# First layer of two feed-forward nets in products of 512 and 256 columns, and other fillers around the last expert quad

### What does this kernel compute?

```python
D_MODEL = 1024
SEQ = 256
N_GROUPS = 4
EXPERTS_PER_GROUP = 8
EXPERT_FF = 256
D_FF = 4 * D_MODEL

def squared_relu_mlp(x, w_up, w_down):
    h = jax.nn.relu(x @ w_up)
    return (h * h) @ w_down

def second_block(...):
    ...
        x = x + y
        x = x + squared_relu_mlp(rms_norm_2(x, norm_mlp[i]), mlp_w_up[i], mlp_w_down[i])
    ...

def hierarchical_moe(...):
    ...
    for gi in range(N_GROUPS):
        hid = (jax.nn.silu(jnp.einsum("td,edf->tef", t, expert_w_gate[gi]))
               * jnp.einsum("td,edf->tef", t, expert_w_up[gi]))
        hid = hid * combine[:, gi, :, None].astype(hid.dtype)
        y = y + jnp.einsum("tef,efd->td", hid, expert_w_down[gi])
    return y.reshape(b, l, d)
```

### Which lines change?

`up` now takes low and high activations as one operand of 2x256 columns (`both_parts`). One product of 512 columns adds high weight by low activation into the first half of a bank and high by high into the second; one product of 256 columns adds low weight by high activation to the first half. A block of 128 features has a bank of its own. ScalarE copies the half with the small sums out, VectorE adds the other half, and one instruction does ReLU and square. The first two blocks of each net (`first_pair`) are computed as before. Each fp32 call of `keep_going` shows as two products in the trace. The calls ahead of the last quad go from 44 to 22; 9 are put behind its up products and 12 behind its transposition.

```diff
--- before.py
+++ after.py
@@ -289,13 +289,18 @@
 
     taken["arena"] = 0
     hidH, hidL = [parts(n, "arena", c, 2 * 4 * SEQ).rearrange("p (a c t) -> p a c t", a=2, c=4) for n, c in (("hidden_hi", 0), ("hidden_lo", 2048))]
-    xTL = cube(parts("xT_lo", "X1", NT * D, KD * SEQ), KD)
+    low_and_high = nc.alloc_sbuf_tensor_at("xT_lo_hi", [P, 2, (placed["xT"] - placed["X1"]) // 4 - NT * D], F32R, offset=placed["X1"] + 4 * NT * D)[:, :, 0:KD * SEQ]
+    xTL, xTH = cube(low_and_high[:, 0, :], KD), cube(low_and_high[:, 1, :], KD)
     whi = cube(parts("w_hi", "arena", 6144, 2 * UNIT), 2)
     o_hi = [parts(f"att_o_hi{i}", n, c, HALF_U) for i, (n, c) in enumerate((("X1", 0), ("X2", 0), ("params", 2 * D), ("arena", 4096)))]
     relu_t = cube(arena[:, 18304:18304 + 2 * 512], 2)
     pool_hi = parts("pool_hi", "arena", 16384 - KD * FF, KD * FF)
     turned_x = cube(arena[:, 14336:14336 + 2 * SEQ], 2)
-    xTH = cube(parts("xT_hi", "xT", 0, KD * SEQ), KD)
+
+    def both_parts(k):
+
+        return low_and_high[:, :, k * SEQ:(k + 1) * SEQ]
+
 
     gates = X1[:, :, :].rearrange("p (t b) d -> p t b d", t=NT)
     wba = cube(sm(KD * 8), KD)
@@ -1250,12 +1255,14 @@
                     flag = pe.value_load(ovi[0:1, 0:1], min_val=0, max_val=1)
                 if last_one:
                     scatter(s_, order[n - 1], False, False)
-                    keep_going(44, 5, P // 2)
+                    keep_going(22, 5, P // 2)
                 if q < SPILLED:
                     up_quad(s_, q)
                 if q == SPILL_QUAD and s_ is None:
                     up_spill()
-                if n and not last_one:
+                if last_one:
+                    keep_going(9, 5, P // 2)
+                elif n:
                     y_copied(s_, order[n - 1])
                 if q == 0 and s_ is None:
                     carry(1, range(4))
@@ -1269,6 +1276,8 @@
                 if n and not last_one:
                     scatter(s_, order[n - 1], n == 1 and s_ is not None, False)
                 turn_hidden(s_, q)
+                if last_one:
+                    keep_going(12, 5, P // 2)
                 if q == 0 and s_ is None:
                     gathered(None, SECOND + 1)
                     gathered(None, SECOND + 2)
@@ -1441,19 +1450,18 @@
                         last = mm(B[0][:, c * SEQ:(c + 1) * SEQ], feature(w_hi, k, c), xTL[:, k, 0:SEQ], start=False, stop=(k == KD - 1 and c == 1))
                 last.then_inc(S("up"), 1)
 
-            def up(q, j, jj=0, wait=True):
+            def up(q, j, jj=0):
                 w_hi, w_lo = ready(q, jj)
                 if q == 0:
                     first_pair(w_hi, w_lo)
                 for pr in range(1 if q == 0 else 0, 2):
-                    if wait:
-                        pe.wait_ge(S("relu"), jj * 4 + (16 * m + 2 * j + pr - 3))
-                    for cc in range(2):
-                        c = 2 * pr + cc
+                    if j > 1 or (j, pr) == (1, 1):
+                        pe.wait_ge(S("square_steps"), jj * 12 + (3 * (16 * m + 2 * j + pr - 2) + 1))
+                    for c in (2 * pr, 2 * pr + 1):
                         for k in range(KD):
-                            for w_, x_, n in ((w_hi, xTH, 0), (w_hi, xTL, 1), (w_lo, xTH, 2)):
-                                last = mm(B[4 + (2 * j + pr) % 4][:, cc * SEQ:(cc + 1) * SEQ], w_[:, k * 512 + c * P:k * 512 + (c + 1) * P], x_[:, k, 0:SEQ],
-                                          start=(k == 0 and n == 0), stop=(k == KD - 1 and n == 2))
+                            at = slice(k * 512 + c * P, k * 512 + (c + 1) * P)
+                            mm(cube(B[4 + c], 2), w_hi[:, at], both_parts(k), start=(k == 0), stop=False)
+                            last = mm(B[4 + c][:, 0:SEQ], w_lo[:, at], xTH[:, k, 0:SEQ], start=False, stop=(k == KD - 1))
                     last.then_inc(S("up"), 1)
 
             def down(q, j, jj=0, first=False, final=False):
@@ -1468,8 +1476,8 @@
                     if final or n == 3:
                         last.then_inc(S("mlp_down"), 1)
 
-            up(0, 0, wait=False)
-            up(1, 1, wait=False)
+            up(0, 0)
+            up(1, 1)
             down(2, 0, first=True)
             with pe.Fori(0, 3) as jj:
                 up(3, 2, jj)
@@ -1482,7 +1490,7 @@
         mlp(0)
 
         pe.wait_ge(S("bands_in"), 16)
-        pe.wait_ge(S("relu"), 16)
+        pe.wait_ge(S("square_steps"), 3 * 15 + 1)
         pe.wait_ge(S("pool_in"), 1)
         def from_first(c):
 
@@ -1894,25 +1902,27 @@
             for i in range(NT):
                 mean_square(1 + 2 * m, i, "res", NT + 5 * m + i + 1).then_inc(S("ms"), 1)
 
-            def relu(j, jj=0):
+            def small_sums(j, jj=0):
                 for pr in range(2):
                     n = 16 * m + 2 * j + pr
                     sc.wait_ge(S("up"), jj * 4 + (n + 1))
                     if n >= 2:
                         sc.wait_ge(S("squared"), jj * 4 + (n - 1))
-                    bank = B[0] if (j, pr) == (0, 0) else B[4 + (2 * j + pr) % 4]
-                    act(relu_t[:, pr, :], bank, ACT.Relu).then_inc(S("relu"), 1)
-
-            relu(0)
+                    for cc in range(2):
+                        half = slice(cc * SEQ, (cc + 1) * SEQ)
+                        last = act(relu_t[:, pr, half], B[0][:, half] if (j, pr) == (0, 0) else B[4 + 2 * pr + cc][:, 0:SEQ], ACT.Copy)
+                    last.then_inc(S("small_out"), 1)
+
+            small_sums(0)
             split_hi(m, 2)
-            relu(1)
+            small_sums(1)
             split_hi(m, 3)
             with sc.Fori(0, 3) as jj:
                 split_hi(m, 4, jj)
-                relu(2, jj)
+                small_sums(2, jj)
                 split_hi(m, 5, jj)
                 split_hi(m, 6, jj)
-                relu(3, jj)
+                small_sums(3, jj)
                 split_hi(m, 7, jj)
 
         for q in range(2):
@@ -2645,14 +2655,21 @@
                 for pr in range(2):
                     hs = slice(2 * pr, 2 * pr + 2)
                     r_ = cube(relu_t[:, pr, :], 2)
-                    dve.wait_ge(S("relu"), jj * 4 + (16 * m + 2 * j + pr + 1))
-                    steps = jj * 8 + 2 * (16 * m + 2 * j + pr)
-                    tt(r_, r_, r_, ALU.mult).then_inc(S("square_steps"), 1)
+                    dve.wait_ge(S("small_out"), jj * 4 + (16 * m + 2 * j + pr + 1))
+                    steps = jj * 12 + 3 * (16 * m + 2 * j + pr)
+                    if (j, pr) == (0, 0):
+                        dve.nop().then_inc(S("square_steps"), 1)
+                    else:
+                        for cc in range(2):
+                            last = tt(r_[:, cc, :], r_[:, cc, :], B[4 + 2 * pr + cc][:, SEQ:2 * SEQ], ALU.add)
+                        last.then_inc(S("square_steps"), 1)
                     dve.wait_ge(S("square_steps"), steps + 1)
+                    stt(r_, r_, 0.0, r_, ALU.max, ALU.mult).then_inc(S("square_steps"), 1)
+                    dve.wait_ge(S("square_steps"), steps + 2)
                     if wait and pr == 0:
                         dve.wait_ge(S("mlp_down"), jj * 2 + (11 * m + j - 1))
                     nc.vector.tensor_copy(hidH[:, j % 2, hs, :], r_).then_inc(S("square_steps"), 1)
-                    dve.wait_ge(S("square_steps"), steps + 2)
+                    dve.wait_ge(S("square_steps"), steps + 3)
                     tt(hidL[:, j % 2, hs, :], r_, f32(hidH[:, j % 2, hs, :]), ALU.subtract).then_inc(S("squared"), 1)
 
             square(0, wait=False)
```

### What did one profiled run look like?

The page is one execution under the profiler, slowest core; times in us unless marked ns, Lnnn a source line. Parts: engine busy times, 40 slices in busy tenths (PEclk is TensorE's granted clock), DMA queues, the critical chain, the costliest instruction groups (busy, mean ns, idle before and its releaser), DMA issues.

```text
span 1010.5 us, 15264 instructions
## 1 busy us (share of the span) xinstructions
PE 954.0 (94%) x6451; PEld 761.6 (75%) x6451; DVE 549.7 (54%) x844; ACT 386.7 (38%) x493; POOL 30.7 (3%) x49
## 2 busy tenths in 40 slices
PE   8999989999998998497999999999999999999997
PEld 7998886677775434142568888999999899999995
DVE  5885473996674102010087667564466685565564
ACT  4554502773252111010066445433443454433341
POOL 1400100003000000000000000000000000000000
PEclk9999999999999999798999999999999999999999
DMA  9824330445789999999996523454454444554421
GB/s 328 255 97 167 125 129 1 159 175 210 290 333 359 420 420 419 421 419 419 368 337 246 199 85 115 175 208 170 170 212 158 166 167 168 202 212 167 166 83 42
DMA packets 66700, 226.37 MB, mean 224 GB/s; under 512 B 4032, under 2 KB 5344, under 8 KB 54224
## 3 DMA queue, kind: packets, MB, share of 16 engines
q1 hardware_dynamic: 64784, 220.20, 57.5%
q0 software_dynamic: 1632, 5.26, 1.7%
q10 hardware_dynamic: 224, 0.07, 0.0%
HBM read 224.46 MB, written 1.05 MB: 223 GB/s over the span
## 4 chain that ended last, share of the span: by engine, by line
PE 80%; DVE 9%; DMA 6%; ACT 3%; issue 2%; SPq 0%; DVEq 0%; ACTq 0%
PE bank L1455 17%; PE bank L1466 16%; PE bank L1177 5%; PE bank L724 5%; PE bank L1319 4%; PE bank L741 2%; PE bank L1046 2%; PE bank L1088 2%; PE bank L1381 2%; PE bank L1235 2%; PE bank L1213 2%; DMA X_xT<-in_expert_w_up 2%; DMA arena<-in_expert_w_up 2%; PE bank L1323 2%; DMA ring<-in_expert_w_up 2%
## 5 line engine op out<-in xcount | busy, mean ns | idle before, releaser
L2547 DVE TENSOR_TENSOR w_lo<-ring,w_hi 128x2048 fp32r<-128x2048 f32 x76 | 170.6, 2288 | 86.2 <-ACT w_hi L1807 86.1
L1807 ACT ACTIVATE w_hi<-ring 128x2048 fp32r<-128x2048 f32 x76 | 141.2, 1910 | 92.5 <-PE bank L1466 86.7
L1455 PE MATMUL bank<-xT_hi,w_lo 128*128 128x256 f32 x480 | 135.8, 283 | 0.0
L1455 PE MATMUL bank<-xT_lo,w_hi 128*128 128x256 f32 x480 | 135.8, 283 | 0.0
L1455 PE MATMUL bank<-xT_hi,w_hi 128*128 128x256 f32 x480 | 135.8, 283 | 0.0
L1466 PE MATMUL bank<-w_hi,hidden_hi 128*128 128x512 f32 x256 | 99.8, 390 | 0.0
L1466 PE MATMUL bank<-w_lo,hidden_hi 128*128 128x512 f32 x256 | 99.8, 390 | 0.0
L1466 PE MATMUL bank<-w_hi,hidden_lo 128*128 128x512 f32 x256 | 99.6, 389 | 0.0
L1455 PEld LDWEIGHTS bank<-xT_hi,w_hi 128*128 128x128 f32 x480 | 92.1, 192 | 0.5
L1455 PEld LDWEIGHTS bank<-xT_lo,w_hi 128*128 128x128 f32 x480 | 92.1, 192 | 0.5
L1455 PEld LDWEIGHTS bank<-xT_hi,w_lo 128*128 128x128 f32 x480 | 92.1, 192 | 0.0
(11 more groups left out here) (589 smaller groups left out, 1775.7 us busy)
## 6 DMA issues: line engine op xcount, KB each, us to landing
ring<-in_mlp_w_up SPq DMA_DIRECT2D x32, 1024.0 KB, 7.0
ring<-in_mlp_w_down SPq DMA_DIRECT2D x32, 1024.0 KB, 6.0
ring<-in_w_in SPq DMA_DIRECT2D x22, 1024.0 KB, 7.7
ring<-in_expert_w_gate SPq DMA_DIRECT2D x16, 1024.0 KB, 12.6
ring<-in_expert_w_up SPq DMA_DIRECT2D x16, 1024.0 KB, 14.6
ring<-in_expert_w_down SPq DMA_DIRECT2D x16, 1024.0 KB, 17.0
arena<-in_expert_w_down SPq DMA_DIRECT2D x12, 1024.0 KB, 21.4
ring<-in_attn_w_qkv SPq DMA_DIRECT2D x12, 1024.0 KB, 9.2
```

Source lines behind the costliest of these rows:

```text
L1455: last = mm(B[4 + (2 * j + pr) % 4][:, cc * SEQ:(cc + 1) * SEQ], w_[:, k * 512 + c * P:k * 512 + (c + 1) * P], x_[:, k, 0:SEQ], start=(k = ...
L1807: act(whi[:, n % 2, half], slot(u)[:, half], ACT.Copy).then_inc(S("split_hi"), 1)
L2547: tt(wlo[:, u % SLOTS, half], slot(u)[:, half], f32(whi[:, n % 2, half]), ALU.subtract).then_inc(S("split_lo"), 1)
```

### How fast was the old version?

| | before |
|---|---|
| time, median of 3 runs | 1011.73 us (1011.12 to 1012.62) |
| profiled execution | 1012.3 us, span 1010.5 us |
| TensorE busy | 954.0 us (94%) |
| VectorE busy | 549.7 us (54%) |
| ScalarE busy | 386.7 us (38%) |
| chain that ended last: products of `up` (L1455) | 17% of the span |
| the same, products of `down` (L1466) | 16% |
| products of `up`, 128x256 (L1455) | 1440, 283 ns each, overlapping |
| products of `down`, 128x512 (L1466) | 768, 389 to 390 ns each, overlapping |
| ScalarE, ReLU of a bank, 128x512 (L1904) | 598 ns |
| VectorE, square, 128x512 (L2650) | 692 ns |
| VectorE, sum with a bank, 128x256 (L2439) | 421 ns |
| ScalarE, half a bank out, 128x256 (L1769) | 383 ns |
| VectorE, low part of half a unit, 128x2048 (L2547) | 2288 ns |

### What did the forecast say?

The prediction took TensorE to bound the feed-forward nets. From 1011.7 us it subtracted 6.0 for 480 fewer products and 2.1 at the last quad (0.4 + 1.7), giving 1003.6 us, range 1001.0 to 1007.5.

### What happened to the run time?

The kernel needs nearly the same time, 0.14% less.

| | before | after |
|---|---|---|
| time, median of 20 runs | 1012.26 us (1009.87 to 1013.72) | 1010.29 us (1009.6 to 1012.32) |
| ratio after/before | | 0.9986, 95% interval 0.9981 to 0.9992 |
| span of the profiled execution | 1010.5 us | 1008.1 us |
| TensorE products | 6451 | 5969 |
| VectorE busy | 549.7 us | 571.5 us |

The ratio is worked out from the single runs and is not the quotient of the two medians (0.998): by it the kernel got 1.4 us faster, by the medians 2.0. The forecast was 8.1. The two traces, of one execution each, place the difference. First the two nets: the chain of waits of the kernel before, then of the kernel after (start us, length us, what, count), where each net begins and ends.

The account below looks back on a forecast made before the run.

Parts of the forecast that it names:

- TensorE bounds the nets: Feed-forward nets: TensorE busy for all 40 us from 680 us, so 480 fewer products save 6.0 us.
- VectorE's four more sums and ScalarE's copies cause no stall: Per `up`: VectorE gets 1.7 us more, ScalarE 0.3; work behind it takes about 9 us, inside the `down`'s 10.9.
- The forecast's way to slower: Nets: VectorE delivers low parts late, 14 `up`s wait 0.7 us each, nothing gained at the quad, 1015.5 us; slower 0.03.
- each product saved is worth 12.5 ns: Nets: 12.5 ns of each product don't depend on its columns; 480 x 12.5 ns = 6.0 us saved.
- the up weights land near 487.5 us: Last quad: up weights land four transfers, 10 us, ahead of the last down weights, which land near 497.5 us.
- this wait is free: Last quad: fillers end at 486.2 us, up weights land near 487.5, up products end near 494.7 instead of 498.2.
- the fillers behind the up products put the down products at 500.3 us: Last quad: nine calls (2.0 us), transposition (0.7), twelve calls (2.7) put down products at about 500.3, against 500.7: 0.4 gained.
- the down products then run at the full clock, worth 1.7 us: Last quad: with TensorE kept busy, down products take 3.7 us instead of 5.38, a gain of 1.7 us.
- almost nothing: Last quad: gain from the earlier start of the down products, about 500.3 us against 500.7.

### Why was the prediction right and wrong?

**Main cause of the outcome.** The kernel got 2.0 us faster by the medians (1012.26 to 1010.29 us) and 1.4 us by the ratio (0.9986, interval 0.9981 to 0.9992), because 480 fewer products save 2.9 us in the two feed-forward nets, while the new fillers around the last expert quad take some of it back. With the old fillers and the new products the kernel took 1008.73 us, ratio 0.9960 (0.9943 to 0.9978) to a median of 1012.24. The forecast was 1003.6 us, a gain of 8.1. By the traces 3.1 us of it are missing in the nets (2.9 in place of 6.0) and 2.5 at the quad, where 2.1 us of gain were forecast and the trace has the quad end 0.4 us later. Of these 2.5 us, 0.6 are a later start of the stage, ahead of anything that the change touches. The remaining 0.5 us, by the medians, is not placed; it is less than the scatter between executions (1009.6 to 1012.32 us after).

- **That TensorE bounds the nets, and that VectorE's four more sums and ScalarE's copies cause no stall: right.** TensorE is busy for all 145 us from 640 us, and 32 pairs of products at 353 ns fill the whole of an `up`. VectorE's share of the 40 us from 680 us rose from 20.74 to 23.70 us only, and behind an `up` it was done 7.9 us later, where about 9 were forecast and the `down` lasts 10.94. The forecast's way to slower, with each `up` waiting for low parts, did not come about.
- **That each product saved is worth 12.5 ns: right in its mechanism, too large for this order, and the larger of the two steps that failed.** The figure came from a `down` (48 products of 512 columns in 10.91 us, 227.3 ns apart) and an `up` (96 of 256 in 11.51 us, 119.9 ns apart), both runs of one width. In the changed kernel wide and narrow products alternate, and a pair takes 353 ns, not 347.2. So an `up` fell from 11.51 to 11.29 us and not to 11.11, the `down` behind it rose from 10.91 to 10.94, and the nets gave 1.4 + 1.5 = 2.9 us instead of 6.0. With eight wide products in a row and then eight narrow ones, the same work otherwise, they stand 226 to 230 and 119 ns apart, an `up` takes 11.15 us, and the nets give 5.4 us. The pair stayed at 353 ns with the wide operand as one run of columns or as four, and with the high weights in both products and the narrow one adding to the other half of the bank; so it is the alternation of widths, not the layout, the weights or the half of the bank.
- **That the up weights land near 487.5 us: 1.4 us too early.** I had put them four whole transfers, 10 us, ahead of the last down weights; they landed at 488.93. The 22 filler calls ended at about 486.9, so TensorE idled for 2.2 us, where the forecast had it idle for 1.3 (486.2 to 487.5).
- **That this wait is free: wrong, the step that failed at the quad.** The forecast sized the up products, behind this wait, at their old 7.12 us. The granted clock was 1.00 while the fillers ran, fell at the end of the idle time (0.82 in the half microsecond from 488.5 us), and was 0.50, that is 1.2 GHz, in the stretch from 489; the up products took 8.62 us, and 9.12 to 9.82 in four other kernels with 22 calls. With 32 calls instead the idle time was 0.4 us, the clock stayed at 1.00, the up products took 7.07 us, and the kernel 1008.99 us (ratio 0.9974, interval 0.9965 to 0.9984). The Trainium skill, TensorE: Matmul & The Clock Gate, section What's actually happening, has the throttled state as the default, released by activity, and lists two states, 1.2 and 2.4 GHz; the trace agrees, with its 0.50 and 1.00.
- **That the fillers behind the up products put the down products at 500.3 us: wrong by what came before.** The two groups of fillers and the transposition between them were sized rightly, as 5.4 us on the path (2.0, 0.7 and 2.7), and took 5.2; with the old fillers the down products start 2.5 us behind the up products. (The forecast's own terms add up to 500.1 us, not 500.3.) But the up products ended at 497.69 instead of 494.7 us, and the down products started at 502.91.
- **That the down products then run at the full clock, worth 1.7 us: right in the trace (3.62 us against 5.38), wrong as a gain of the fillers.** With the old fillers and the same wait ahead of them they took 3.69 us, at a granted clock of 1.00 where the kernel before had 0.56. The 5.38 us were those of one execution, and I read them as a fixed cost.

From the end of the scatter ahead of the fillers to the end of the down products it took 24.7 us before, 24.5 after, 23.4 with 32 calls ahead, and 23.0 with the old fillers and the new products. The last two both keep the full clock and still differ by 0.3 us: with 32 calls the up products start 2.3 us sooner behind the scatter (7.5 against 9.8 us), but the fillers behind them hold the down products back by 2.8 us (5.2 against 2.5). So with the clock kept up the new placing gains nothing, close to the forecast's "almost nothing", and the fall of the clock adds 1.1 us.

What stays open: what TensorE does when the width changes, and how often the clock falls ahead of the down products in executions that were not profiled. That decides how much of the 3.5 us with the old fillers is the products' alone; the nets of that trace save 2.9 as well. The 32 calls and the grouped order were each profiled once.

### What carries over to other kernels?

A distance between products that was read from a run of one width holds for runs of one width: where wide and narrow products can be grouped, try that (it made the nets 2.5 us shorter, in one trace), and price an alternating order from an alternating order. Fillers that keep TensorE's clock up must reach to the landing of the data that they bridge; cut short of it by 2 us they freed nothing, as the stage waits for the landing all the same, and cost 1.5 us in the stage behind. Fillers placed behind a stage are on the path as soon as they outlast the wait that they fill. A duration at the reduced clock in one execution is no fixed cost: look for it in a second trace before it becomes a term of a sum.

### What was not expected of the hardware?

- Alternating fp32r products of 512 and 256 columns took 353 ns a pair, against 348.4 ns on average with eight of a kind in a row. The narrow ones came 0.24 us behind the wide ones. The delay even reached into the next stage: 48 products of 512 columns took 10.94 us behind an alternating `up`, 10.91 behind a uniform or grouped one.
- The `N / 2.4 + 2.5` ns that the Trainium skill gives for an isolated product (TensorE: Matmul & The Clock Gate, section Back-to-back issue gap) would make 109.2 and 215.8 ns. The products here, each with its own weight load, stood 119.9 and 227.3 ns apart; the measurement decides. As an estimate from that figure of the Trainium skill, one product fewer would save 2.5 ns, and 480 of them 1.2 us; the grouped order measured 5.4.
- A moving operand of one, two or four separate runs of columns made no difference to an fp32r product of 512 columns (352.5 to 353 ns a pair).
- An idle time of 2.2 us ahead of the up products brought the granted clock to 0.50; one of 0.4 us left it at 1.00. The same wait needn't have the same end: behind 2.5 us between the up and the down products it was 0.56 in one execution and 1.00 in another, with the same fillers.
